# First attention layer of a two-layer decoder step: one retention head and one prompt head inside each sample's turn

## The edit

The stages 3, 4 and 5 become one stage, `attention_pe`, `attention_act`, `attention_dve` and `attention_pool`. Turn `b` of the sample attention now holds retention head `b` and prompt head `b`, in pieces between its own. The first comes `ret.scores(b)`, and the last `prompt.outputs(b)`.

Along with that:

- **Buffers.** One bank, bank 3, serves the retention scores and sums and the prompt transposes; bank 5 the retention outputs, the prompt state and the prompt outputs; bank 6 the sample states and the prompt scores. The sample scores have one bank (2) where they had two. Transposed probabilities go through banks 0 and 1, the banks of the keys, in two parts of 8 pages. There is one buffer where there were two for the decay matrix, the retention states, the masked scores and the prompt's softmax.
- **States.** `k_spread` (64 x 8 x 64, DVE) replaces `rv_bd` (64 x 8 x 128). The states of one head are 8 matmuls of 64 x 64 by 64 x 128, four by four, where they were 2 of 64 x 64 by 64 x 512. DVE updates one head's half at a time (64 partitions x 512).
- **Head transposes** are spread over the gates: two groups after each of the 8 column tiles, and the last behind them.
- **Projection.** The slots are taken in pairs (0,1), (2,3), (4), (5,6). The two prompt tiles are as before. The 64 sample tokens of a pair are computed with two stationaries of 128 x 64, whose outputs go to partitions 0 to 63 and 64 to 127 of one bank, in alternation.
- **Square roots** of the query and key norm stand on ACT behind slot 4, ahead of slots 5 and 6.
- **Weights.** `w_out` goes to ring slots 3, 4 and 1 when the last keys are through, and three of the six prefetched expert pieces wait for the end of the output projection.

```diff
+            for pair in ((0, 1), (2, 3), (4,), (5, 6)):
+                for n in pair:
...
+                    for t in range(2):
+                        wait_pos(pe, "proj_taken", idx - PROJ_BANKS + 1)
+                        b = bank[1 + idx % PROJ_BANKS]
+                        for k in range(KC):
+                            mm = pe.matmul(b[:, :], xnT[:, k, P * t:P * t + P], slot_k[n % N_SLOTS][:, k, :],
+                                           start=(k == 0), stop=(k == KC - 1))
...
+                for k in range(KC):
+                    for i, n in enumerate(pair):
+                        mm = pe.matmul(b[NS * i:NS * i + NS, :], xnT[:, k, SEQ:NT], slot_k[n % N_SLOTS][:, k, :],
                                        start=(k == 0), stop=(k == KC - 1))
...
+                turn_heads_pe(pe, 2 * c)
+                turn_heads_pe(pe, 2 * c + 1)
...
+            def states(self, h, half):
+                if half == 0:
+                    pe.wait_ge(sem("k_spread"), h + 1)
+                    wait_pos(pe, "pm_max", h)
+                else:
+                    pe.wait_ge(sem("st_updated"), 2 * h + 1)
+                for n in range(4):
+                    mm = pe.matmul(bank[6][rows(h), DV * n:DV * n + DV], k_spread[R, 4 * half + n, :],
+                                   q_tok["rv"][R, 2, DV * h:DV * h + DV], start=True, stop=True)
...
+        def attention_pool(pool):
...
+            for b in range(DEC_BATCH):
+                if b:
+                    values_load(pool, 4 * b)
+                    values_load(pool, 4 * b + 1)
+                if b + 1 < HEADS:
+                    load_dmat(pool, b + 1)
+                if b:
+                    values_load(pool, 4 * b + 2)
+                    values_load(pool, 4 * b + 3)
+                if b % 2 == 1:
+                    store_state(pool, b // 2)
+                    if b + 1 < HEADS:
+                        load_state(pool, b // 2 + 1)
...
             pe.wait_ge(sem("sm_ready"), 1)
+            pe.wait_ge(sem("turn_taken"), len(TURNS))
+            for b in range(DEC_BATCH):
+                last = b > 0
+                ret.scores(b)
+                turn_keys(b, 0)
+                ret.states(b, 0)
+                turn_keys(b, 1)
+                ret.outputs(b)
+                scores(b, 0)
                 if last:
+                    turn_probs(b - 1, 0)
+                ret.states(b, 1)
+                turn_keys(b, 2)
                 if last:
+                    values(b - 1, 0)
+                ret.sums(b)
+                scores(b, 1)
+                if last:
+                    turn_probs(b - 1, 1)
+                prompt.scores(b)
+                turn_keys(b, 3)
+                if last:
+                    values(b - 1, 1)
+                scores(b, 2)
+                prompt.turn(b)
                 if last:
                     turn_outputs(b - 1)
+                scores(b, 3)
+                own_scores(b)
+                prompt.outputs(b)
```

More of the change, by code:

```diff
@@ L386, in even_turn_act @@
[L386 to L398 removed]
+        TURNS = [(x, j) for x in ("rq", "rk", "mq", "mk") for j in range(4)] + [("dec", 0)]
@@ L454, in sums @@
-            def sums(h):
-                pe.wait_ge(sem("head_sq_or_T"), h + 1)
-                if h >= 1:
-                    pe.wait_ge(sem("head_root_or_exp"), h)
-                pe.matmul(bank[4][:, 0:NT], ones[:, :], ro_sq, start=True, stop=True).then_inc(sem("ret_sum"), 1)
-            pe.wait_ge(sem("turn_taken"), len(TURNS))
-            scores(0)
-            for h in range(HEADS):
-                if h + 1 < HEADS:
-                    scores(h + 1)
-                if h:
-                    sums(h - 1)
-                outputs(h)
-                states(h)
@@ L913, in sample_attn_act @@
             act.wait_ge(sem("sm_ready"), 1)
-            for b in range(DEC_BATCH + 1):
-                now, last = b < DEC_BATCH, b > 0
-                if now:
-                    keys(b, 0)
+            act.wait_ge(sem("stored"), 64)
+            for b in range(DEC_BATCH):
+                last = b > 0
+                keys(b, 0)
                 if last:
-                    exps(b - 1)
-                if now:
-                    keys(b, 1)
-                    scores(b, 0)
+                    exps(b - 1, 0)
+                keys(b, 1)
+                ret_squares(act, own, b)
+                scores(b, 0)
@@ L923, in sample_attn_act @@
                 if last:
-                    take_probs(b - 1)
-                if now:
-                    keys(b, 2)
-                    scores(b, 1)
-                    keys(b, 3)
-                    scores(b, 2)
-                    scores(b, 3)
-        def sample_attn_dve(dve, own):
+                    take_probs(b - 1, 0)
+                    exps(b - 1, 1)
+                keys(b, 2)
+                ret_root(act, own, b)
+                scores(b, 1)
+                if last:
+                    take_probs(b - 1, 1)
@@ new lines, in attention_act, with attention_dve @@
+                keys(b, 3)
+                pm_exps(act, own, b)
+                scores(b, 2)
+                pm_take_turned(act, own, b)
+                scores(b, 3)
+                pm_take_outputs(act, own, b)
+            for part in range(2):
+                exps(DEC_BATCH - 1, part)
+                take_probs(DEC_BATCH - 1, part)
+            act.wait_ge(sem("st_stored"), 64)
+            act.wait_ge(sem("stored"), 80)
+        def attention_dve(dve, own):
+            ret, prompt = RetentionDVE(dve, own), PromptDVE(dve, own)
```

765 lines of the change are left out of this document (351 added, 414 removed).

## The program it belongs to

```
rq, rk, rv, rg, mq, mk, mv = split(xn @ w_in)         # 512,512,1024,1024,512,512,512 columns
retention (8 heads, dk 64, dv 128), per head h:
  o = (q k^T * decay_h) v  +  q s0 * decay            # s0: a stored state per sample; none for the prompt
  s_new = s0 * decay + (k * decay)^T v                # an output, per sample and for the prompt
  y_ret = silu(rg) * rmsnorm(o)
MoBA (8 heads of 64), q and k normed and rotated:
  prompt: causal softmax attention over the 256 tokens
  sample: 2048 cached keys and values in pages of 128; of 8 blocks of 256 keys the 3 with the
          largest gate (query . mean key) count, and the sample's own 8 tokens
h = h + concat(y_ret, y_moba) @ w_out
```

## Baseline

| | us |
|---|---|
| median of 3 runs (1986.65 to 1989.42) | 1988.46 |
| the profiled execution, its own time | 1970.72 |
| its span, first to last instruction | 1969.1 |
| PE busy in the span | 1670.7 (85%) |
| DVE busy | 616.6 (31%) |
| ACT busy | 379.9 (19%) |
| mean granted clock of PE | 0.873 |

### One profiled run, no edit

One profiled execution on the slowest core, in us unless ns is written; L12 is line 12 of the kernel. 1 busy time (PEld: TensorE's weight loads), 2 busy tenths in 40 slices (PEclk: granted clock), 3 DMA queues, 4 the chain that ended last, 5 costly groups with the idle time before them and its releaser, 6 DMA issues.

```text
span 1969.1 us, 35830 instructions
## 1 busy us (share of the span) xinstructions
PE 1670.7 (85%) x15041; PEld 1067.0 (54%) x15041; DVE 616.6 (31%) x1516; ACT 379.9 (19%) x951; POOL 117.7 (6%) x194
## 2 busy tenths in 40 slices
PE   5999999778776949989893699999989958899894
PEld 2445665445554645555552376777665645555562
DVE  2212244444441131111112367666671031111112
ACT  1001201354551111100101223333321011010010
POOL 0000110112231010000002000000000010000001
PEclk9999855589887959999995799999987969999996
DMA  9271211399878028999985324455423087999983
GB/s 296 86 264 35 68 43 49 99 341 316 314 265 325 18 78 292 381 384 356 380 292 166 66 75 133 127 145 163 138 68 119 2 308 236 374 372 383 375 305 94
DMA packets 228178, 409.99 MB, mean 208 GB/s; under 512 B 16664, under 2 KB 97273, under 8 KB 227961
## 3 DMA queue, kind: packets, MB, share of 16 engines
q1 hardware_dynamic: 187488, 326.39, 47.2%
q0 software_dynamic: 16000, 53.16, 8.4%
q10 hardware_dynamic: 24524, 28.07, 4.8%
HBM read 366.46 MB, written 41.12 MB: 207 GB/s over the span
## 4 chain that ended last, share of the span: by engine, by line
PE 57%; DVE 4%; issue 3%; DMA 3%; ACT 1%; POOL 1%; ACTq 0%; POOLq 0%; DVEq 0%
PE bank L1339 18%; PE bank L1833 11%; PE bank L1359 8%; PE bank L2202 4%; PE bank L1041 3%; PE bank L1876 2%; PE bank L1887 2%; PE bank L1325 1%; PE bank L1094 1%; PE bank L1903 1%; PE bank L234 1%; PE bank L1385 1%; DMA arena<-y_slots,slot_i 1%; PE bank L1846 1%; DVE xnT L243 1%
## 5 line engine op out<-in xcount | busy, mean ns | idle before, releaser
L1339 PE MATMUL bank<-ring,arena 128*32 128x256 f32 x6144 | 359.4, 388 | 42.4 <-issue 40.5
L1339 PEld LDWEIGHTS bank<-ring,arena 128*32 128x32 f32 x6144 | 208.0, 112 | 177.7 <-issue 67.4
L1833 PE MATMUL bank<-xnT,ring 128*128 128x320 f32 x768 | 227.7, 453 | 0.9 <-ACT catT L1776 0.9
L1833 PEld LDWEIGHTS bank<-xnT,ring 128*128 128x128 f32 x768 | 149.8, 200 | 65.2 <-issue 13.0
L1359 PE MATMUL bank<-ring,arena 128*32 128x256 f32 x3072 | 171.7, 379 | 1.4 <-issue 1.4
L278 PE MATMUL bank<-ring,xnT 128*128 128x512 f32 x336 | 146.7, 600 | 6.6 <-DVE xnT L243 6.6
L1460 DVE TENSOR_TENSOR arena<-arena,bank 128x128 f32<-128x128 f32 x96 | 27.7, 288 | 396.2 <-ACT arena L1404 396.2
L1359 PEld LDWEIGHTS bank<-ring,arena 128*32 128x32 f32 x3072 | 100.9, 110 | 66.1 <-issue 1.7
L794 PE MATMUL bank<-ident,ring 128*128 128x128 f32 x512 | 86.4, 316 | 37.9 <-ACT ring L876 18.4
L278 PEld LDWEIGHTS bank<-ring,xnT 128*128 128x128 f32 x336 | 64.6, 193 | 88.4 <-issue 81.3
L1404 ACT ACTIVATE arena<-bank 128x128 f32<-128x128 f32 x96 | 26.7, 278 | 399.7 <-PE bank L1339 399.7
(11 more groups left out here) (340 smaller groups left out, 1972.0 us busy)
## 6 DMA issues: line engine op xcount, KB each, us to landing
ring<-in_w_expert_up SPq DMA_DIRECT2D x32, 2048.0 KB, 19.5
ring<-in_w_expert_gate SPq DMA_DIRECT2D x32, 2048.0 KB, 14.4
ring<-in_w_expert_down SPq DMA_DIRECT2D x32, 2048.0 KB, 10.9
ring<-in_cache_k SPq DMA_DIRECT2D x128, 256.0 KB, 4.6
ring<-in_cache_v POOLq DMA_DIRECT2D x128, 256.0 KB, 4.8
ring<-in_w_in_even SPq DMA_DIRECT2D x9, 2048.0 KB, 12.8
ring<-in_w_in_odd SPq DMA_DIRECT2D x16, 1024.0 KB, 9.8
arena<-x_slots ACTq DMA_DIRECT2D x32, 384.0 KB, 7.1
```

The lines of the kernel that those rows point to most:

```text
L1339: mm = pe.matmul(bank[2 + s][pair_rows(p), 0:256].rearrange("p (q n) -> p q n", q=2), x_in[par][:, k, 32 * s:32 * s + 32], w[:, :, k, P * ...
L1833: mm = pe.matmul(bank[c % 3][:, 0:NT], w[:, k, P * (c % 4):P * (c % 4) + P], xnT[:, k, 0:NT], start=(k == 0), stop=(k == KC - 1))
```

## Measured

Change in run time: -3.5%.

The median fell from 1987.56 us (four runs beside it, 1973.5 to 1989.4) to 1915.95 us (1912.4 to 1917.1): a ratio of 0.965 with an interval of 0.961 to 0.970. The kernel before spreads over 16 us from run to run, so both kernels were run again, in turn on another chip: 1979.39 and 1917.87 us, ratio 0.969 (0.967 to 0.971). The gain is 62 to 72 us; 79 was forecast. The profiled executions took 1970.7 before and 1916.5 after. Ratios leave out executions that lie more than 1.5% above the fastest of their kernel; here that is one of 1899.74 us with the states' edit.

What follows compares the result with a forecast made beforehand. PE was taken to bound the kernel, with padded projection work and half-clock or idle time to win. Start 209, first turn 31, seven turns 273, states 12, tail 21.5 gave 546.5; 79 us off 1988.5 is 1910, range 1868 to 1956 (8 in 10).

Steps and rivals of the forecast that it cites:

- Projection: Sample halves of a slot pair run side by side: 18 groups, 125.6 us for 146.5, gain 20.9; attention starts at 209.
- PE's work and waits in a turn: Merged attention turn: 28.5 us of PE work and 6.5 of waits, 35 us at full clock.
- three named DVE waits: PE waits in a turn: fourth key group 1.7 us, states half 1 1.3, last key quarter 1.7.
- Turn of 39: Merged attention turn: 35 us at full clock plus 4 for clock dips; seven turns make 273.
- The dips of the clock: Merged turn: gaps of 1.7 us twice a turn lower PE's clock, adding 4 us; bounds 0 and 28.5.
- the rival of half clock throughout: Merged stage: narrow work holds the clock at 1.2 GHz, turn 59 us, total 2056, slower by 67; chance 0.05.
- Retention states: Single buffer: POOL's store and load queue behind page loads; PE waits 4 us in three turns, 12 in all.
- First turn: First merged turn, without probabilities, values and exponentials and with part of the waits: 31 us.
- Tail: End of the attention to output projection: 21.5 us for 25.9 before; perhaps 2 more from the halves, not counted.
- The sum: 209 + 31 + 273 + 12 + 21.5: output projection at 546.5 against 625.6, 79 us gained; nothing changes behind.
- The base: Gain of 79 taken off the median 1988.5, 17.7 above the profiled execution of 1970.7: 1910.
- The queues rival: Merged stage: in-order queues with single buffers cost more, turn 44 us, 40 gained, total 1948; chance 0.20.

Runs made afterwards that it cites:

- the states' edit: Kernel after, with POOL's store and load of the retention states ahead of the second pair of value quarters in odd turns: 1884.12 us, ratio 0.950 to before.
- The filling: Kernel before, with 12 products of 128 x 128 by 192 columns on constant data added ahead of each head's retention sum: 1988.0 us, beside 1974.09 for before.
- `ret.update` first: The states' edit, plus DVE's update of the state's first half ahead of the first block maxima: 1880.82 us, ratio 0.950 to before.
- the fastest kernel: The states' edit and `ret.update` first, plus the second block maxima behind the last key quarter on DVE: 1873.08 us, ratio 0.946 to before.

## Afterwards

### Why the prediction was right, and where it was not

The forecast (1910, own range 1885 to 1935) held: 1916. Four steps stood as worked out, two terms were too small, one too large, and two errors cancelled: too large a gain, taken off too high a base. The places of the square roots, the head transposes and `w_out` were never changed back alone; only their sums are checked.

- **Projection: right.** The start of the attention was put at 209 and came at 210.8. The 1.8 are the wait on the packed queries and a projection of 127 us where 125.6 was said. That halves run side by side is shown by the alternation undone. The quarters that it was taken from did not quite show it: they took 134 ns a record, and a fourth of 436 is 109. The halves lose next to nothing, 7.09 us where a full group takes 6.98.
- **PE's work and waits in a turn: right.** Of the three named DVE waits, 1.7, 1.3 and 1.7 were put and 1.40, 1.44 and 1.59 measured, at the named places; the mask costs 0.89 for 1.1. The 16 narrow records fell to 1.95 us as taken, against 3.52. PE's 29.5 us in the best turn, with the states early and the clock at 1.00, stand against 28.5. Table loads and exponentials end no wait over 1.2 us within the turns, and the first expert work waits 16.25 us on its slots (16.16 in the second profile of before), not on weights.
- **Turn of 39: right** for the four that don't wait for states (37.6, 39.2, 37.7 and 41.2, on average 38.9). The dips of the clock, put at 4 us from a single row, are 0 to 6, since PE is busy 29.5 to 35.7 us in such turns. The dip behind that row was taken as 5 us long; before, the clock is at 0.50 there from 520.9 to 527.7, which is 6.8. With the states early a turn with the same waits takes 35.9 to 36.1 us at 1.00, 37.6 at 0.95 and 38.9 at 0.91. The filling shows the half that was only argued, that broad products between narrow ones lift the clock; the rival of half clock throughout is out.
- **Retention states: mechanism right, size wrong.** Place, turns (2, 4, 6) and chain were as put. The last page load was 4.7 us into turn 2 and not 4, store and load took 10.9 and not 10.5, and PE came at 9.6 and not 10.5: 6.07 in place of 4. In turn 6 the page loads ended only 6.1 us into the turn and the store landed after 6.5, hence 9.71. Sum 18.3 for 12. What the step left out is the clock: behind each such wait PE ran at 0.50 for 9 to 14 us, and with that the states cost about 36 us in all between these two profiles, three times the 12.
- **First turn: too small.** 31 was put, 35.9 measured: two waits on DVE of 2.33 and 2.81 us, and a clock of 0.76. With `ret.update` first it is 31.5: the waits are 1.6 us less (one of 3.52 is left) and PE is busy 2.8 less, at 0.84. So the step did not count the block maxima ahead of the update, nor the clock that goes with their wait.
- **Tail: too large** by 4.0 (17.5 for 21.5). The halves save the 2 us or so that the step left out, since PE waits 5.59 on the exponentials and not 7.74; the rest is not taken apart.
- **The sum** put the output projection at 546.5; it came at 563.6, 17 late. Of that the start is 1.8, the first turn 4.9, the state waits 6.3, the rest of turns 2, 4 and 6 (125.5 for 3 x 39) 8.5, the other four turns -0.3 and the tail -4.0. Behind it the output projection saved 2.2, the routing took 1.5 more and all from the first expert work on 8.5 more.
- **The base.** The profiled execution was forecast at 1892 and took 1916.5, 24.5 off. The median is only 6 off, because its gain was taken off a median of before that lay 17.7 above its own profile, while after the two agree within 1 us. By the gain, 79 was forecast for 62 to 72. The number was better than its working.
- **The queues rival** (turn 44, chance 0.20) had 40 us gained in the profile, the forecast 79; 62.0 is halfway between. Turns 1 to 6 average (504.92 - 246.68) / 6 = 43.0, near its 44, but not by the hand-overs between engines that it named: of the 26.8 us that turns 2, 4 and 6 take above 3 x 39, 18.3 are waiting for the states, which the early store takes away. That too is an in-order queue with a single buffer, but POOL's, which rival and forecast both had as a term of 12.

The Trainium skill ("TensorE: Matmul & The Clock Gate", Part 3, The mechanism) would have the weight loads of two halves that share their rows stand beside no matmul. The pair needs twice the loads of a single slot, and its 32 records took 7.09 us where a single slot's 16 took 7.08: the added loads show nowhere, and the measurement decides. The Trainium skill ("TensorEngine Tiling (Array Packing)", Key Properties) also has a change of mode drain PE. The prediction put an estimated 2.4 us a turn on that and left it out of its sum. PE's 29.5 us in the best turn against 28.5 worked out leave 1 us for it, if the other terms stand; no run changes the mode alone.

### What to carry to other kernels

Where a stage of narrow products runs at the low clock though PE is busy, try it in pieces between the broad products of another stage: here its records took about half as long there (1.95 us for 3.52), and the prompt heads cost nothing. When stages are merged and buffers halved, ask at each single buffer which queue stores and refills it and what stands ahead of that in the queue: eight page loads ahead of one store cost half as much as the whole change won. Price a long idle of PE with the clock behind it: the three here (2.5 to 9.7 us) cost 4 to 7 us each beyond their length. Short ones (1.5 us) can be worth less than their length (8.9 us of them gave 3.0, in one pair of profiles). A step moved within a queue pays only if PE is not about to need what it now delays.

### What the runs showed of the hardware

- PE busy 98% of 109 us stayed at 1.2 GHz on products of few rows or columns; with 30.7 us of broad work added (at full clock) its clock was at 0.70, and the same 16 records of 8 columns took 1.95 us in place of 3.52.
- Idles of 6.07, 2.47 and 9.71 us were followed by 8.9, 13.6 and 9.8 us at a granted clock of 0.50. Idles of 1.3 to 1.6 us were sometimes followed by a shorter dip of about 3 us and sometimes not: with the states early, turns 2 and 3 have the same waits within 0.2 us, and granted clocks of 1.00 and 0.91. In the fastest kernel, with less idle, some turns are still at 0.87. What decides it stays open.
- Two series on column halves issued one after the other took 12.29 us, not 2 x 7.08, and 7.09 when they alternate.
- POOL waited 3.6 to 7.3 us behind the issue of the same state store of 512 KB until it had landed, in a stage where the DMA engines are 0.6 to 0.8 busy.
